# The fold of a finished block's sums moved behind the second dot product of the next unit

### What is the reference?

```python
def peer_ffn(h, w_q, sub_keys, u_tab, v_tab):      # 8 heads, 16 experts each
    def one_block(xb):                              # 128 tokens
        q = (xb @ w_q).reshape(PEER_BLOCK, PEER_HEADS, 2, PEER_HALF)
        s = jnp.einsum('thpd,pkd->thpk', q, sub_keys).astype(jnp.float32)
        ...
        top_s, pos = lax.top_k(cand_s, PEER_TOPK)
        idx = jnp.take_along_axis(cand_i, pos, axis=-1)
        wts = jax.nn.softmax(top_s, axis=-1).astype(xb.dtype)
        act = jax.nn.gelu(jnp.einsum('thkd,td->thk', u_tab[idx], xb)) * wts
        return jnp.einsum('thk,thkd->td', act, v_tab[idx])
    ...
        x = layer_norm(DN_ALPHA * x + g2 * ffn_lat, ln_g[i, 1], ln_b[i, 1])
```

### Which lines change?

`finish` gets a `yield` behind its two folds, and is no longer entered at the end of the unit. Instead it is entered at step j = 1 of the next unit, behind that step's `u_dot` and ahead of its `v_sum`; `block_begin` goes there too. In that unit step j = 0 ends early, so that the first route step and the first steps of the other work come one step later. The order holds for every engine.

```diff
--- before.py
+++ after.py
@@ -568,6 +568,7 @@
         m = self.m
         for n in range(2):
             self.fold(l, b, n)
+        yield
         self.spread(gate, "b")
         yield
         for n in range(2):
@@ -616,8 +617,6 @@
             nxt = self.route(l, u + 1, *units[u + 1]) if u + 1 < len(units) else iter(())
             if u:
                 b, h = units[u - 1]
-                if h == 0:
-                    self.block_begin(l, b)
                 if h == 7:
                     names = ("mod", "peer", l, 5, b), ("ln_g", l, 1, b), ("ln_b", l, 1, b)
                     self.fetch(names[0], m.mod_row(l, 5, STREAM[b]), m.mod_stored(l, 5), "b")
@@ -632,11 +631,16 @@
                     self.u_gather(l, u, j)
                     self.u_dot(l, u, j, units[u][0])
                 if u:
+                    if j == 1 and h == 0:
+                        next(ends, None)
+                        self.block_begin(l, b)
                     if j == 3:
                         self.diagonals(l, u - 1, 1)
                     self.v_gather(l, u - 1, j)
                     if j % 2:
                         self.v_sum(l, u - 1, j - 1, b, h)
+                if u and h == 0 and j < 1:
+                    continue
                 next(nxt, None)
                 if u == 0 and len(order) > 2:
                     next(rest, None)
@@ -651,7 +655,6 @@
                 for _ in ends:
                     pass
                 ends = self.finish(l, b, *names)
-                next(ends)
         if close:
             run(extra)
         run(ends, iter(close))
```

### What did one profiled run look like?

One profiled execution on the slowest core, in us unless ns is written; L12 is line 12 of the kernel. 1 busy time (PEld: TensorE's weight loads), 2 busy tenths in 40 slices (PEclk: granted clock), 3 DMA queues, 4 the chain that ended last, 5 costly groups with the idle time before them and its releaser, 6 DMA issues.

```text
span 3522.2 us, 35023 instructions
## 1 busy us (share of the span) xinstructions
PE 2557.2 (73%) x12888; PEld 1190.7 (34%) x12888; DVE 2065.6 (59%) x5112; ACT 519.0 (15%) x1007; POOL 1521.4 (43%) x1609
## 2 busy tenths in 40 slices
PE   6678867755567876655688575556756898999998
PEld 1233222111112322111253221113312584957765
DVE  0358777656778778876313677768997273222311
ACT  1121011100012211100221110012111131120200
POOL 0036576546766777777200257775567100000000
PEclk8889888787867987788799678877868899999999
DMA  8789999999999999999541699998999666667577
GB/s 310 257 324 367 359 408 393 396 401 403 409 398 360 407 408 399 372 409 409 222 140 53 231 405 409 409 409 329 405 335 386 260 259 227 237 256 240 211 259 259
DMA packets 363673, 1156.36 MB, mean 328 GB/s; under 512 B 33713, under 2 KB 33969, under 8 KB 362477
## 3 DMA queue, kind: packets, MB, share of 16 engines
q0 software_dynamic: 232144, 849.51, 61.9%
q1 hardware_dynamic: 130940, 304.36, 24.1%
q10 hardware_dynamic: 416, 0.23, 0.0%
HBM read 1152.84 MB, written 1.15 MB: 328 GB/s over the span
## 4 chain that ended last, share of the span: by engine, by line
PE 39%; DMA 28%; DVE 23%; POOL 5%; issue 3%; ACT 2%; SPq 0%; DVEq 0%; ACTq 0%; POOLq 0%
DMA BIG<-in_p_v_dram,IDX 15%; DMA BIG<-in_p_u_dram,IDX 9%; DVE BIG L1959 8%; PE PS L1092 8%; PE PS L1158 7%; PE PS L1362 6%; PE PS L1380 6%; POOL BIG L2363 5%; PE PS L1256 2%; PE PS L1350 2%; DVE SC L2157 1%; PE PS L1120 1%; DMA WR<-in_w_mod_dram 1%; DMA WR<-in_a_w_in_dram 1%; DVE I L1883 1%
## 5 line engine op out<-in xcount | busy, mean ns | idle before, releaser
L1158 PE MATMUL PS<-BIG,DG 64*64 64x512 f32 x6144 | 1010.9, 788 | 658.5 <-DMA BIG<-in_p_v_dram,IDX 587.0
L2363 POOL DMA_INDIRECT BIG<-in_p_u_dram,IDX x768 | 738.3, 961 | 883.6 <-ACT SCU L1525 243.9
L1959 DVE CUSTOM_DVE_ANT_0 BIG<-BIG,PS 128x1024 f32<-128x1024 f32 x768 | 929.0, 1216 | 270.0 <-DMA BIG<-in_p_u_dram,IDX 264.9
L2363 POOL DMA_INDIRECT BIG<-in_p_v_dram,IDX x768 | 739.8, 963 | 345.1 <-DVE ACTV L1959 149.0
L1158 PEld LDWEIGHTS PS<-BIG,DG 64*64 64x64 f32 x6144 | 268.9, 163 | 1284.4 <-issue 1054.4
L1092 PE MATMUL PS<-WR,HT 128*128 128x512 f32 x640 | 294.0, 613 | 10.4 <-DMA WR<-in_a_w_in_dram 7.0
L1362 PE MATMUL PS<-HT,WR 128*128 128x128 f32 x2048 | 257.9, 287 | 5.0 <-DMA WR<-in_mlp_w_dram 5.0
L1362 PEld LDWEIGHTS PS<-HT,WR 128*128 128x128 f32 x2048 | 249.0, 202 | 15.1 <-issue 8.9
L1380 PE MATMUL PS<-WR,BIG 128*128 128x512 f32 x512 | 226.4, 597 | 0.0
L1092 PEld LDWEIGHTS PS<-WR,HT 128*128 128x128 f32 x640 | 122.2, 196 | 174.6 <-issue 164.7
L1380 PEld LDWEIGHTS PS<-WR,BIG 128*128 128x128 f32 x512 | 97.1, 192 | 117.6 <-issue 117.3
(11 more groups left out here) (320 smaller groups left out, 2707.1 us busy)
## 6 DMA issues: line engine op xcount, KB each, us to landing
WR<-in_mlp_w_dram SPq DMA_DIRECT2D x128, 1024.0 KB, 5.4
WR<-in_w_mod_dram SPq DMA_DIRECT2D x48, 1024.0 KB, 12.3
WR<-in_b_w_in_dram SPq DMA_DIRECT2D x18, 1024.0 KB, 8.7
WR<-in_a_w_in_dram SPq DMA_DIRECT2D x16, 1024.0 KB, 11.0
WR<-in_p_w_q_dram SPq DMA_DIRECT2D x16, 1024.0 KB, 8.3
BIG<-in_dsa_w_dram POOLq DMA_DIRECT2D x16, 1024.0 KB, 7.6
BIG<-in_p_u_dram,IDX POOLq DMA_INDIRECT x768, 10.0
BIG<-in_p_v_dram,IDX POOLq DMA_INDIRECT x768, 10.0
```

The source lines that it names most:

```text
L1158: mm = self.e.matmul(pv[64 * i:64 * i + 64, 2 * r + n, :], dg[p, :], row[p, n * 512:n * 512 + 512], start=h == 0 and j == 0, stop=h == 7 a ...
L1959: self.e.tensor_tensor_reduce(row, row, xp, 1.0, 0.0, ALU.mult, ALU.add, m.ACTV[:, u % 4, j:j + 1]).then_inc(*self.done("dot", l, u, j))
L2363: self.e.indirect_dma_start(row, None, m.A[f"p_{table}"], bass.IndirectOffsetOnAxis(ap=m.IDX[:, u % 4, j:j + 1], axis=0)).then_inc(*m.GR.l ...
```

### What were the times without the change?

| what | value |
|---|---|
| median of 3 runs | 3520.42 us |
| the profiled execution: its time, its span | 3523.4 us, 3522.2 us |
| PE busy in the span | 2557.2 us (73%) |
| DVE busy | 2065.6 us (59%) |
| ACT busy | 519.0 us (15%) |
| POOL busy | 1521.4 us (43%) |
| mean transfer rate | 328 GB/s |
| chain that ended last | PE 39%, DMA 28%, DVE 23%, POOL 5% |

### Did it help?

Run time stayed within half a per cent, up by 0.47%.

The kernel became slower: 3539.47 us, median of 12 runs (3533.43 to 3546.03), against 3522.46 us (3514.57 to 3532.33) for the kernel before in the same runs. The ratio is 1.0047, 95% interval [1.0034, 1.006], some 17 us. The profiled execution has a span of 3537.2 us, against 3522.2 us.

The account below looks back on a forecast made before the run. It took transfers to bound the kernel where the change acts. About 4 us back at each of three later transitions and 1 to 2 us at the first, 14 us in all, gave 3506 us, range 3493 to 3520 us.

Parts of the forecast that it names:

- The gelu and two dot products fit into VectorE's idle time ahead of the fold, as their rows have landed, and the fold ends at about the old time.: At the second fold: gelu, diagonals and two dot products run inside VectorE's 5.15 us idle time; fold ends near 1048.7 us.
- VectorE is then some 5 us ahead, and half of that is kept.: Behind the fold, VectorE, 94% busy for 16 us, is some 5 us ahead; not all of this comes back.
- TensorE's spread of the gate row: 3.78 us at half clock, moved behind the first sum, where TensorE is busy 15.69 of 16 us; takes back part.
- Half of the 8.5 us of transfers lost behind a fold comes back, as the rows of `u` free their slots earlier.: Behind the second fold 8.5 us is lost; about 4 us returns at three later transitions, 1 to 2 us at the first.
- The ends of the two runs of the layer change by less than 1 us.: At both runs' ends the fold stays where nothing overlaps it; the change is less than 1 us.
- The way to the other side that the prediction named: Behind the fold TensorE, not VectorE, paces: spread and later fold cost 2 to 3 us each, giving about 3530 us.
- A change within 0.5% either way: Whole kernel: time within 0.5% of before, chance 0.57; faster by over 0.5% had 0.36, slower by over 0.5% 0.07.

### Why was the prediction wrong?

It forecast 3506 us, in a range of 3493 to 3520 us, and the kernel takes 3539.47 us: the sign was wrong.

- *The gelu and two dot products fit into VectorE's idle time ahead of the fold, as their rows have landed, and the fold ends at about the old time.* Right at the second fold, in part elsewhere. There VectorE's wait for the fold fell from 5.15 to 1.33 us, that for the gelu from 1.76 to 0.28 us, and the fold ended at 1047.9 us where 1048.7 us was forecast. But the rows had not all landed: at three of the four folds the dot products waited for theirs, 6.0 us in all. And at the third fold, where the wait was shorter (3.69 us), the fold ended 2.5 us later than before. One reason was overlooked: ScalarE's copies for the fold wait for the VectorE instruction that stands just ahead of it, now the second dot product, and so they began 1.4 to 4.6 us behind the sums that they copy. No run took that wait out; the fastest kernel of the runs still has it. On the gelu: 1.28 us of its old delay was a load of its table that came in behind the fold's copies, and now runs ahead of them. The Trainium skill, "ScalarE: Activation LUTs", section "What ACT_TABLE_LOAD costs", has about 1283 ns for such a load; by the load alone, this trace agrees. The 1380 ns of drain that the section adds to a switch don't show in it: the load began 0.01 us behind a copy, and the gelu 0.02 us behind the load.
- *VectorE is then some 5 us ahead, and half of that is kept.* This is the step that failed. The prediction weighed TensorE's spread of the gate row (matmuls that copy a row to all partitions, for the products at a block's end) as something that takes back a part, and overlooked the route scores (a matmul that the next unit's choice of rows starts from), which the skipped step moves too. In the order of a step the sum of weighted rows of `v` stands ahead of both, so both fell behind the next block's first sum, which waits for the fold (5.49 us at the second, 7.30 us at the third) and then runs for 3.69 us with the clock at 1.2 GHz (the granted clock was 0.50 in 1404 to 1410 us). VectorE has one dot product ready in that time and then waits. Over the four block ends that is 15.2 us for the scores and 6.0 us for the gate row, against 10.8 us saved ahead of the folds: 10.4 us more of waiting.
- This is the main cause, and the runs show it: the order of the small pieces, not the fold's new place. With both pieces put back ahead of the first sum, and the products with the gate row one step earlier with them, the fold left where the change put it, both waits were gone at all four folds and the kernel took 3516.49 us, ratio 0.9977 [0.9966, 0.9988] to the kernel before, where the changed kernel has 1.0047. With the spread alone put back and the block's end a step earlier it was 0.9986, with the scores alone 1.0011, and with both pieces behind the sum but the fold in its old place 1.0027 [1.0016, 1.0038].
- The parts don't add. The spread's place alone is worth 0.30% (1.0047 to 1.0017), the gated products one step earlier another 0.31% (to 0.9986), the scores' place then 0.09% (to 0.9977), but 0.36% when it is put back first (1.0047 to 1.0011). So the order on TensorE is one part, and that on VectorE another: ready products that stand behind an instruction that waits for the scores can't fill its wait. All of them act on the same wait of VectorE behind the fold, and whatever has work ready for it hides the rest. Each difference is known to about 0.15%, so the order of their sizes is not settled.
- *Half of the 8.5 us of transfers lost behind a fold comes back, as the rows of `u` free their slots earlier.* This failed too. Reckoned as the prediction did it (change of the rate times the length of the stretch, over the full 409 GB/s), 1.8 us came back in the 22 us behind the second fold and 1.6 us more were lost in the 22 us behind the third. GpSimd's next gather waited 4.61 us for a dot product before and 4.53 us for the first sum after at the second fold: two rows of `u` further on, the next slot of the ring of gathered rows holds a row of `v`, which only that sum frees. At the other folds the wait grew, at the third from 3.28 to 5.95 us. This may be why the kernel with both pieces put back gains some 8 us and not 14; no run parts it from other reasons.
- *The ends of the two runs of the layer change by less than 1 us.* Right in the first, whose last fold begins 5.4 us later (1718.04 us against 1712.68 us, and not near 1722 us as the list of folds has it), which is the lag that was there already at the last unit of that run. Wrong in the second: the lag grows by 3.5 us between the 47th of the 48 units (a unit is one block and one head) and the last fold. With only the end of a block one step later in the kernel before (ratio 1.0013 [1.0004, 1.0022]) 3.3 us of that came, as more pieces of the other work, some 1.9 us each, are left between the last sums: seven behind the last gelu in the changed kernel, five before. The kernel with the fold in its old place and both pieces behind the sum shows 3.6 us.
- The way to the other side that the prediction named, TensorE pacing the stretch behind the fold, at about 3530 us, was the nearer mechanism, but it named the spread alone and not the scores. It priced 2 to 3 us for each fold; between the units around them, the third and fourth cost 7.1 and 5.8 us and the first two -1.8 and 0.3 us. Why the first fold cost nothing, though VectorE waits 2.4 us longer there, and why 3.4 us of the fourth came a unit late, was not isolated. A change within 0.5% either way had a chance of 0.57 in the prediction, and the loss of 0.47% just falls into it; as its forecast was a gain, that is luck.

### What carries over to other kernels?

When work is moved in a program whose one order holds on every engine, list for each engine what stood in the wait beside it. Here the wait of VectorE was filled, but TensorE's wait of 5 to 9 us was emptied, and the small results that VectorE needs next came out behind a long instruction. Put small pieces that another engine waits for ahead of the wait, and work that is ready ahead of work that still waits: these two orders moved this kernel from 1.0047 to 0.9977, with the same work on every engine. And when the place of a step moves, look at the marks that are set at that place: a wait that was harmless there can become the last one.

### What did the runs show of the hardware that was not expected?

- TensorE's granted clock was near 0.50 (its level of 1.2 GHz) where the first sum of a block ran: 0.50 in 1052 to 1058 us before and 0.54 in 1046 to 1052 us after, and 0.50 in 1404 to 1410 us in both. The 16 matmuls of a pair of rows took 3.69 us there, and 1.95 us where the granted clock was 1.00 (1030.5 to 1032.6 us before). The spread costs what the clock of its place makes of it: in the trace of the kernel after, its four matmuls took 1.98 us at 1052.24 us (granted clock 1.00 in 1052.0 to 1054.2 us) and 3.78 us at 1408.70 us (0.50 in 1408.7 to 1412.4 us).
- A shared ring of slots that two engines free in turn is as late as the slower of them. GpSimd's wait behind the second fold was 4.61, 4.53 and 4.71 us in three kernels (before, after, both pieces ahead), although VectorE's next dot product began 2.7, 0.0 and 4.1 us behind the end of the fold. The sizes are alike only there: at the first fold they are 4.61, 7.62 and 8.36 us.
